# Turning round GpSimd's two steps in the input stage of a hybrid RG-LRU and attention block

## The diff under test

In GpSimd's loop over the positions of the input stage the sum of a key or query unit is issued ahead of the bf16 copy of a convolution unit, where it was issued behind it. The operations, their buffers and their waits are the same. Both come at one position only where a key or query unit is followed by a convolution unit: k0 u0, q0 u1 and q3 u2, three times in each of the eight tiles of latents. The sums at the other positions, and the additions for the norm behind both, keep their places.

```diff
@@ -1508,6 +1508,11 @@
             for kc in range(8):
                 x_add(0, kc)
             for p in range(NU + 4):
+                if unit(p - 3, "kq") and units[p - 3][0] > 0:
+                    u = QK[units[p - 3]]
+                    pool.wait_ge(v_t1, u - 1)
+                    pool.wait_ge(v_t2, u - 1)
+                    tt(t1[u % 5][:, :], t1[u % 5][:, :], t2[(u - 2) % 3][:, :], ALU.add).then_inc(p_t, 1)
                 if unit(p - 2, "u"):
                     t, _, m = units[p - 2]
                     u = un(t, m)
@@ -1516,11 +1521,6 @@
                     pool.wait_ge(v_conv, u + 1)
                     pool.wait_ge(d_xcbo[u % 4], 16 * (u // 4))
                     gpsimd.tensor_copy(out=xcbo[u % 4][:, 0:k1 - k0], in_=xco[u % 4][:, 0:k1 - k0]).then_inc(p_xcb, 1)
-                if unit(p - 3, "kq") and units[p - 3][0] > 0:
-                    u = QK[units[p - 3]]
-                    pool.wait_ge(v_t1, u - 1)
-                    pool.wait_ge(v_t2, u - 1)
-                    tt(t1[u % 5][:, :], t1[u % 5][:, :], t2[(u - 2) % 3][:, :], ALU.add).then_inc(p_t, 1)
                 for _, t, kc in behind(p, "x"):
                     x_add(t, kc)
                 for _, _, c in behind(p, "m"):
```

## What the kernel has to compute

```python
def dw_conv(u, w, bias):          # taps at offsets -2, -1, 0, +1
    l = u.shape[1]
    up = jnp.pad(u, ((0, 0), (CONV_LEFT, CONV_WIDTH - 1 - CONV_LEFT), (0, 0)))
    out = bias
    for j in range(CONV_WIDTH):
        out = out + up[:, j:j + l] * w[j]
    return out

def rotate_axis(x, cos, sin):
    half = x.shape[-1] // 2
    x1, x2 = x[..., :half], x[..., half:]
    return jnp.concatenate([x1 * cos - x2 * sin, x2 * cos + x1 * sin], axis=-1)

def heads_prep(t, n_heads, gain, tables):
    b, l, _ = t.shape
    t = rmsnorm(t.reshape(b, l, n_heads, HEAD_DIM), gain)
    if tables is not None:
        t = apply_axial_rope(t, tables)   # rotate_axis on either half of the head
    return t

def hybrid_mixer(h, hc, ...):
    u, g, q, k, v, ga, gb = split_in(h @ w_in)          # h (4096, 1024), w_in (1024, 6144)
    uc, gc, qc, kc, vc, gac, gbc = split_in(hc @ w_in)  # 256 context tokens
    xl, xcx = dw_conv(u, conv_w, conv_b), dw_conv(uc, conv_w, conv_b)
    lru_lat, _ = bidirectional_rglru(xl, xcx, ...)      # gates: matmuls of the convolution's output
    ya = (lru_lat * jax.nn.gelu(g)) @ w_out_lru
    q_l, k_l = heads_prep(q, 8, q_norm, tables), heads_prep(k, 2, k_norm, tables)
    k_c = heads_prep(kc, 2, k_norm, None)
    attn_lat = block_attention(q_l, [k_c ; k_l], [v_c ; v_l])
    yb = attn_lat @ w_out_attn
    return (jax.nn.sigmoid(ga) * ya + jax.nn.sigmoid(gb) * yb) @ w_out
```

## Baseline

| | |
|---|---|
| time, median of 3 runs | 4135.27 us (4125.02 to 4137.58) |
| the profiled execution's own time | 4148.81 us |
| its span on the slowest core, and the span of all cores | 4147.3 us, 4085.5 to 4147.3 us |
| PE busy | 3490.1 us (84%) |
| VectorE (DVE) busy | 2809.6 us (68%) |
| ScalarE (ACT) busy | 2315.7 us (56%) |
| GpSimd (POOL) busy | 688.7 us (17%) |
| mean granted TensorE clock, all cores | 0.932 to 0.939 |

### One profiled run, no edit

How to read it: one execution, slowest core, us unless ns; L and a number is a source line. 1 busy time by engine, 2 the same in 40 slices (tenths; PEclk the granted TensorE clock), 3 DMA queues, 4 the chain that set the end, 5 groups by cost and what they waited for, 6 DMA issues and landing times.

```text
span 4147.3 us, 56159 instructions; the slowest of 8 cores (4085.5 to 4147.3 us)
## 1 busy us (share of the span) xinstructions
PE 3490.1 (84%) x15260; PEld 1481.7 (36%) x15260; DVE 2809.6 (68%) x3024; ACT 2315.7 (56%) x3030; POOL 688.7 (17%) x694
## 2 busy tenths in 40 slices
PE   4687777867768756889989999999999989989989
PEld 1333333323223322234433433433433433433434
DVE  1554455538868974688778778788778778778732
ACT  2666665649788865755445446446446446446410
POOL 3333333211101001040040040030040030030030
PEclk7899988989889978999999999999999999999999
DMA  9566655566757649742352352352352352352264
GB/s 216 151 182 169 180 163 163 148 195 189 200 153 220 197 133 118 116 134 74 92 173 72 95 171 71 95 169 75 92 171 75 90 168 78 93 164 82 85 188 137
DMA packets 282560, 573.98 MB, mean 138 GB/s; under 512 B 46960, under 2 KB 137456, under 8 KB 270384
## 3 DMA queue, kind: packets, MB, share of 16 engines
q1 hardware_dynamic: 213872, 402.33, 32.7%
q0 software_dynamic: 32192, 111.43, 13.0%
q10 hardware_dynamic: 36192, 56.64, 4.5%
HBM read 480.08 MB, written 137.63 MB: 149 GB/s over the span
## 4 chain that ended last, share of the span: by engine, by line
PE 62%; DVE 9%; DMA 9%; ACT 7%; issue 7%; POOL 3%; SPq 3%; another core or an unknown queue 1%; ACTq 1%; DVEq 0%; POOLq 0%
PE psq L942 14%; PE psq L897 10%; PE psq L878 9%; PE psq L945 7%; PE psq L788 6%; PE psq L840 3%; PE psq L851 3%; ACT pt L1157 3%; PE psq L932 3%; DVE acc L1204 3%; PE psq L935 2%; DMA wf<-WT 2%; DMA tab<-TA 2%; DVE xco L1210 1%; DMA t<-qg 1%
## 5 line engine op out<-in xcount | busy, mean ns | idle before, releaser
L1157 ACT ACTIVATE pt<-psq 128x1024 bf16<-128x1024 f32 x1088 | 1095.3, 1022 | 786.5 <-PE psq L878 752.5
L1204 DVE TENSOR_TENSOR acc<-acc,pt 128x1024 f32<-128x1024 f32 x912 | 1156.0, 1268 | 255.8 <-ACT pt L1157 240.6
L897 PE MATMUL psq<-pt,Vt 128*128 128x512 bf16 x2176 | 666.9, 389 | 73.5 <-ACT pt L1157 73.0
L942 PE MATMUL psq<-mt,wr 128*128 128x512 bf16 x2816 | 686.3, 380 | 23.6 <-DVE aT L1204 10.0
L878 PE MATMUL psq<-qh,KT 128*128 128x512 bf16 x2176 | 666.0, 388 | 26.5 <-DMA qh<-Q 25.4
L788 PE MATMUL psq<-hT,wi 128*128 128x512 bf16 (+1 forms) x2016 | 480.1, 395 | 36.5 <-DMA wi<-w_in 28.1
L942 PEld LDWEIGHTS psq<-mt,wr 128*128 128x128 bf16 x2816 | 272.0, 98 | 375.3 <-issue 61.0
L945 PE MATMUL psq<-aT,wr 128*128 128x512 bf16 x1408 | 339.2, 379 | 21.3 <-DVE ost L1210 16.2
L897 PEld LDWEIGHTS psq<-pt,Vt 128*128 128x128 bf16 x2176 | 201.4, 99 | 377.4 <-issue 175.5
L840 PE MATMUL psq<-xcb,gw 128*128 128x512 bf16 (+1 forms) x936 | 229.0, 388 | 123.9 <-ACT abuf L1119 82.1
L851 PE MATMUL psq<-hf,wf 128*128 128x512 bf16 x1024 | 267.5, 416 | 75.2 <-DMA wf<-WT 44.4
(11 more groups left out here) (139 smaller groups left out, 4064.6 us busy)
## 6 DMA issues: line engine op xcount, KB each, us to landing
wr<-WFI SPq DMA_DIRECT2D x176, 512.0 KB, 3.7
wr<-WFO SPq DMA_DIRECT2D x128, 352.0 KB, 3.5
wf<-WT SPq DMA_DIRECT2D x128, 256.0 KB, 4.7
wm<-w_mod SPq DMA_DIRECT2D x24, 1024.0 KB, 20.0
xc<-XC POOLq DMA_DIRECT2D x10, 2176.0 KB, 11.6
t<-qg SPq DMA_DIRECT2D x320, 64.0 KB, 2.0
wr<-WOL SPq DMA_DIRECT2D x64, 320.0 KB, 6.1
x<-xT SPq DMA_DIRECT2D x64, 256.0 KB, 7.9
```

Source lines behind the costliest of these rows:

```text
L897: mm = tensor.matmul(bank[4 + n % 2], lhsT=Vt[:, kc, (h // 4) * 128:(h // 4 + 1) * 128], rhs=pt[i % 4][:, half * 512:(half + 1) * 512], st ...
L942: mm = tensor.matmul(out, lhsT=w[:, o:o + 128], rhs=mt[part][:, :], start=part == 0, stop=last)
L1157: scalar.activation(out=pt[i % 4][:, :], in_=pair[i % 2][:, :], func=AF.Exp, scale=SCL).then_inc(a_exp, 1)
L1204: return vector.tensor_tensor(out=out, in0=a, in1=b, op=op)
```

## Timing with the edit

New time over old: 0.996, so close to no change.

The changed kernel took 4115.67 us (median of 21 runs) against 4136.25 us for the kernel before beside it; the ratio is 0.996, 95% interval 0.9942 to 0.9977. That is 16.5 us less (9.5 to 24), where 30 us were forecast.

The account below looks back on a forecast made before the run. The prediction took the chain of waits in each tile's first half, where TensorE stands still for the heads, as the bound: 24 pairs at 1.26 to 1.47 us, 30 to 35 us, trimmed to 30, from 4135 to 4105 us, range 4092 to 4124.

Parts of the forecast that it names:

- VectorE's wait for the sum disappears at a pair: Where a convolution unit follows a head, VectorE's 1.47 us wait for GpSimd's sum goes away; 24 pairs, 30 to 35 us.
- The copy still starts when it did, and nothing is added: At a pair, the 1.26 us sum fits into 2.45 us of taps; the copy still starts at 615.7, at no cost.
- the 1.3 us by which GpSimd's additions for the norm were to come earlier: GpSimd's additions behind a pair come 1.26 us earlier, since the sum has left their way.
- the predicted chain: First half of each tile: exchange, sine product, taps, GpSimd's sum, qo product, next sum of squares; 1.26 to 1.47 us a pair.
- The rival that was named: Taps beside the sum stretch from 2.45 to 3.8 us, each pair losing 0.3 us net: 4143 us; chance of slower 0.03.
- Something taken off for the exchange at the head of a tile: Other waits, such as the exchange at a tile's head, take back a little of 30 to 35 us, leaving 30 us.

## Review

### Why the prediction was right in its direction and nearly twice too large in its gain

The main cause of the measured outcome: the changed order takes 36 us of VectorE's idle time out of the input stage, but the sum, once it runs beside the convolution's taps on VectorE, holds them, and three taps take 3.27 us where they took 2.45. That is 19.6 us over the 24 places where a convolution unit follows a key or query head (the pairs). With 2.9 us on sine products, 13.4 us of gain are left; 30 us were forecast, and measured were 16.5 us (9.5 to 24), 4136.25 to 4115.67 us at the median, ratio 0.996.

**VectorE's wait for the sum disappears at a pair: right.** The prediction read 1.47 us at one pair, 24 pairs, 30 to 35 us. Over all cores VectorE's idle time for GpSimd's sums fell from 100.8 to 65.0 us (two traces each). At the 24 pairs it fell from 35.5 us to none, in both traces of the changed kernel and on all 8 cores.

**The copy still starts when it did, and nothing is added: wrong, and this is the step that failed.** The prediction set the sum of 1.26 us into the 2.45 us of the taps as if the two engines could not feel each other. The second tap took 1.57 us in place of 0.75, the copy and everything behind it came 0.82 us later, and the 1.3 us by which GpSimd's additions for the norm were to come earlier shrank to about 0.4 (from 5.05 us behind the start of the sine product to 4.65). With a spare sum beside the taps and the old order the taps stretched by the same 19.5 us in all and the kernel took 1.0048 times as long; with the sum at the pairs cut to 64 of 512 columns and the new order they were back at 200 us and the input stage ended 40 us before that of the original kernel, where the changed one ended 18 us before it. TensorE's wait for VectorE's qo product, the end of the predicted chain, fell by 28.5 us with the short sum and by only 14 us in the changed kernel. The missing half is the overlap; it was not lost to waits elsewhere.

**The rival that was named had the right mechanism and was put aside for a bad reason.** The prediction told of taps stretched from 2.45 to 3.8 us and held it unlikely because three-operand products are slow to begin with. What mattered was not the pace but where the operands lie. In the original kernel's trace a sine product (both tensors in SBUF) took 1.07 us beside a GpSimd addition in place of 0.69, while a cosine product with one operand in PSUM kept its 0.74 us beside one. Taps read both tensors from SBUF. The original kernel's trace even has three taps that met an addition; these are its rows, the last two for the addition and the cosine product:

```profile
143.84 3.28 DVE L1210 SCALAR_TENSOR_TENSOR xco<-ub,pp,xco 128x511 f32<-128x511 f32 x3
143.99 1.72 POOL L1484 TENSOR_TENSOR ssx<-ssx,sqx 128x512 f32<-128x512 f32 x1 [2.29 <-ACT sqx L969]
...
617.53 2.94 POOL L1484 TENSOR_TENSOR ssx<-ssx,sqx 128x512 f32<-128x512 f32 x2
...
619.26 0.74 DVE L1210 SCALAR_TENSOR_TENSOR t<-psq,pp,cosb 128x512 f32<-128x512 f32 x1
```

The taps took 3.28 us there, as they do beside the sum in the changed kernel. So the rows that warned were in the trace of the original kernel, and the price of the overlap could be read from them. The rival's size was too large as well: 0.82 us a pair, not 1.35, since only the tap that starts during the sum is held.

The Trainium skill states this in the page "SBUF — State Buffer", section "Who interferes with whom": a VectorE instruction with two SBUF inputs contends with a GpSimd instruction that reads SBUF. Its section "Summary: rules for kernel authors" adds that the second of the two to issue is blocked until the first finishes. The traces agree in the order: the first tap had begun and kept 0.75 us while the sum beside it took 1.65 us in place of 1.26, and the second tap, begun during the sum, took 1.57 us and ended 0.55 us after it. The section "Who interferes with whom" also says that a VectorE instruction with at most one SBUF input, outside the two-port modes, does not contend; here the cosine product kept 0.74 us beside an addition, and the qo product 0.68 us beside the copy and an addition.

**Something taken off for the exchange at the head of a tile: nothing was lost there.** VectorE's wait for the exchange, the DMA that swaps the halves of a head, was 32.4 and 22.6 us in two traces of the same kernel before, 19.7 and 20.5 us in two of the changed one. Whether a few microseconds of that belong to the order stays open. With the sum issued behind the taps and ahead of the copy it was 15.7 us, and that kernel took 0.994 of the time (0.9919 to 0.9961), at least 8 us more gain than its other terms explain; why its exchange waits were short was not settled.

### What to carry to other kernels

When work of GpSimd is moved to run beside VectorE, ask of each VectorE instruction there whether it reads two tensors from SBUF, and charge the overlap to the VectorE instruction that starts during GpSimd's: here 0.82 us of a 1.26 us sum, more than half of what the move brought. Look for a row of the same kernel in which the two already meet, such as an instruction that is longer at one place than at another, before calling the move free. A wait on DMA that changes between two traces is compared with a second trace of the same kernel before it is given to the change.

### What the runs showed that was not expected

A hold-up of this kind falls on single instructions, not on both engines evenly: of three taps beside a sum the first took 0.75 us, the second 1.57 us and the sum 1.65 us, while a sum of 64 columns, recorded with 0.69 us, left three taps at 2.46 us. And running the sum behind the taps, with its full 1.26 us in the open and 0.85 us of waiting, gained no less than hiding it beside them: ratios 0.994 (0.9919 to 0.9961) and 0.996 (0.9942 to 0.9977), whose intervals overlap.
